# Down-projection slots with two neighbouring rows per partition, and attention queries in reverse order

## The edit

A down slot is loaded so that partition p holds the neighbouring rows 2p and 2p + 1 of its 256, one run of 8 KB in place of two of 4 KB. The product that writes the activations puts even and odd hidden units of each 256 apart, so that the turned activations stand in the order of the rows; the matmuls stay as they were.

The queries are written backwards within each block of 128 (the copy out of PSUM reads with step -1), so that the Hankel bias fits them as it was loaded: it goes straight into its buffer, the exchange matrix, its load, its matmuls and the four copies behind them fall away, and the causal mask is mirrored. The attention output is put back in order where it is copied and split, again by backward reads of PSUM. The bias load is issued after chunk 1, as its new buffer held first adaLN weights.

```diff
@@ constants @@
-C_ID, C_TRI, C_ONE, C_IOTA, C_THR, C_PAIR, C_FLIP, C_QUAD = 0, 128, 256, 384, 448, 452, 454, 582
+C_ID, C_TRI, C_ONE, C_IOTA, C_THR, C_PAIR, C_QUAD = 0, 128, 256, 384, 448, 452, 454
-FLIP_AFTER = 6
+BIAS_AFTER = 1
@@ -139,6 +139,14 @@
 def dap(ap, offset, dims):
 
     return bass.AP(tensor=ap.tensor, offset=ap.offset + offset, ap=dims)
+
+
+def backward(ap, blocks):
+
+    dims = [list(ap.ap[0])]
+    if blocks > T:
+        dims.append([T * P, blocks // T])
+    return bass.AP(tensor=ap.tensor, offset=ap.offset + P - 1, ap=dims + [[P, T], [-1, P]])
 
 
 def block_kernel(nc, x, c, w_ada, b_ada, norm1_g, norm2_g, w_in, conv_w, conv_b, w_out_conv,
@@ -424,12 +429,12 @@
                     sp.dma_start(expert[n][:, :], w_gate_up[0, e, P * j:P * j + P, :]).then_inc(slot_landed[n], 16)
                 else:
                     d = (j - UP_SLOTS) * 2 * P
-                    src = w_down[0, e, d:d + 2 * P, :].rearrange("(k p) n -> p k n", p=P)
-                    sp.dma_start(expert[n][:, :].rearrange("p (k n) -> p k n", k=2), src).then_inc(slot_landed[n], 16)
+                    src = w_down[0, e, d:d + 2 * P, :].rearrange("(p k) n -> p (k n)", k=2)
+                    sp.dma_start(expert[n][:, :], src).then_inc(slot_landed[n], 16)
 
             for t in range(T):
                 sp.dma_start(x_sb[:, t, :], x_dram[t]).then_inc(x_landed, 16)
-            sp.dma_start(cst[:, :], consts[:, 0:C_FLIP]).then_inc(rows_landed, 16)
+            sp.dma_start(cst[:, :], consts[:, 0:NCONST]).then_inc(rows_landed, 16)
 
             def ada_half(half):
 
@@ -450,7 +455,6 @@
 
                         sp.dma_start(table, rel_bias_table).then_inc(bias_in, 16)
                         sp.dma_start(hot, buckets).then_inc(bias_in, 16)
-                        sp.dma_start(flip, consts[:, C_FLIP:C_FLIP + 128]).then_inc(bias_in, 16)
                     if n == 1:
 
                         sp.wait_ge(bada_cleared, 1)
@@ -557,10 +561,10 @@
 
             pool.wait_ge(sumsq, 2)
             root(stat[:, 2:4], stat[:, 0:2], D).then_inc(r_x_ready, 1)
-            pool.wait_ge(flip_read, 4)
-
-            nc.gpsimd.affine_select(out=bias_t, in_=bias_t, compare_op=ALU.is_ge, fill=MASKED, base=P,
-                                    pattern=[[0, H], [-1, S]], channel_multiplier=1).then_inc(bias_whole, 1)
+            pool.wait_ge(bias_back, 16)
+
+            nc.gpsimd.affine_select(out=bias_t, in_=bias_t, compare_op=ALU.is_ge, fill=MASKED, base=2 * P - 1,
+                                    pattern=[[0, H], [-1, S]], channel_multiplier=-1).then_inc(bias_whole, 1)
             for h in range(H):
                 pool.wait_ge(osq_done, h + 1)
                 if h >= 1:
@@ -590,7 +594,7 @@
             pe.wait_ge(rows_landed, 16 * 7)
             pe.transpose(ps[:, 7, 0:NVEC], rows, ident[0:NVEC, 0:NVEC]).then_inc(vec_turned, 1)
 
-            pe.wait_ge(bias_in, 48)
+            pe.wait_ge(bias_in, 32)
             pe.matmul(ps[0:H, 6, 0:384], table, hot, start=True, stop=True).then_inc(g_made, 1)
 
             for t in range(T):
@@ -710,7 +714,8 @@
                         pe.wait_ge(scores_read, n)
                     else:
 
-                        pe.wait_ge(flip_read, 4)
+                        wait_evacuated(pe, V0, 0)
+                        wait_evacuated(pe, V0, 1)
                     for m in range(2):
                         q, k = qT[HD * m:HD * m + HD, n, :], kT[HD * m:HD * m + HD, n, :]
                         pe.matmul(ps[:, 2 + m, 0:P], q[:, 0:P], k[:, 0:P], start=True, stop=True)
@@ -793,14 +798,6 @@
                     ada_first_chunk(1, 2 * n - 2)
                     ada_first_chunk(1, 2 * n - 1)
                 product(n)
-                if n == FLIP_AFTER:
-
-                    wait_evacuated(pe, V0, 0)
-                    wait_evacuated(pe, V0, 1)
-                    pe.wait_ge(bias_back, 16)
-                    for b in range(4):
-                        pe.matmul(ps[:, 2 + b, :], flip, hankel[:, 2 * b:2 * b + 2, :], start=True,
-                                  stop=True).then_inc(flip_done, 1)
                 for kind, step in AFTER.get(n, []):
                     if kind == "att":
                         attention(step)
@@ -1014,7 +1011,8 @@
                 wait_product(act, p, h)
                 if p in (Q0, Q1):
                     first = 4 * (p == Q1) + 2 * h
-                    ins = act.activation(qT[:, first:first + 2, :], pair, ACT.Copy, scale=HD ** -0.5)
+                    ins = act.activation(qT[:, first:first + 2, :].rearrange("p b (t n) -> p b t n", t=T),
+                                         backward(src, 2 * T), ACT.Copy, scale=HD ** -0.5)
                 elif p in (K0, K1):
                     first = 4 * (p == K1) + 2 * h
                     ins = act.activation(kT[:, first:first + 2, :], pair, ACT.Copy)
@@ -1054,14 +1052,12 @@
                     act.activation(junk[:, P:P + 1], junk[:, 0:1], ACT.Copy).then_inc(osq_done, 1)
                 if 3 <= n <= H + 2:
                     act.wait_ge(o_turned, n - 2)
-                    act.activation(o_hi[:, n - 3, :], ps[:, 7, 0:S], ACT.Copy, scale=sub[:, 0:1]).then_inc(oT_hi, 1)
+                    act.activation(o_hi[:, n - 3, :].rearrange("p (t n) -> p t n", t=T), backward(ps[:, 7, 0:S], T),
+                                   ACT.Copy, scale=sub[:, 0:1]).then_inc(oT_hi, 1)
 
             split(0)
             h_parts(0)
 
-            act.wait_ge(bias_out, 16)
-            act.wait_ge(ada_used, 4)
-            act.dma_start(hankel, dap(scratch, 0, [[1, P], [384, H], [1, S]])).then_inc(bias_back, 16)
             split(1)
 
             for g in range(4):
@@ -1077,13 +1073,11 @@
                     split(n + 2)
                 if n == 1:
                     h_parts(1)
-                if n == FLIP_AFTER:
-
-                    for b in range(4):
-                        act.wait_ge(flip_done, b + 1)
-                        act.activation(bias_t[:, 2 * b:2 * b + 2, :],
-                                       ps[:, 2 + b, :].rearrange("p (h n) -> p h n", h=2),
-                                       ACT.Copy).then_inc(flip_read, 1)
+                if n == BIAS_AFTER:
+
+                    act.wait_ge(bias_out, 16)
+                    act.wait_ge(ada_used, 5)
+                    act.dma_start(bias_t, dap(scratch, 0, [[1, P], [384, H], [1, S]])).then_inc(bias_back, 16)
                 for kind, step in AFTER.get(n, []):
                     if kind == "att":
                         attention(step)
@@ -1268,8 +1262,10 @@
 
                     h = n - 3
                     v.wait_ge(oT_hi, h + 1)
-                    v.scalar_tensor_tensor(out=o_lo[:, h, :], in0=ps[:, 7, 0:S], scalar=sub[:, 0:1],
-                                           in1=o_hi[:, h, :], op0=ALU.mult, op1=ALU.subtract).then_inc(oT_ready, 1)
+                    v.scalar_tensor_tensor(out=o_lo[:, h, :].rearrange("p (t n) -> p t n", t=T),
+                                           in0=backward(ps[:, 7, 0:S], T), scalar=sub[:, 0:1],
+                                           in1=o_hi[:, h, :].rearrange("p (t n) -> p t n", t=T),
+                                           op0=ALU.mult, op1=ALU.subtract).then_inc(oT_ready, 1)
                 if n < H:
                     v.wait_ge(exp_done, n + 1)
                     own.done(v.reciprocal(inv, sums))
@@ -1581,7 +1577,9 @@
                     own.done(v.scalar_tensor_tensor(out=lin, in0=lin, scalar=1.0, in1=glu, op0=ALU.add, op1=ALU.mult))
                     own.wait()
                     v.wait_ge(sig_ready, i + 1)
-                    v.tensor_tensor(act_sb, lin, sig, ALU.mult).then_inc(act_ready, 1)
+                    v.tensor_tensor(act_sb.rearrange("p (j c n) -> p j n c", j=2, c=2),
+                                    lin.rearrange("p (j n c) -> p j n c", j=2, c=2),
+                                    sig.rearrange("p (j n c) -> p j n c", j=2, c=2), ALU.mult).then_inc(act_ready, 1)
                     if p == 0:
                         accumulate(m)
                     if not (last and p == 1):
```

More of the change, by code:

```diff
@@ L65 @@
 M_SH1, M_SC1, M_SH2, M_SC2 = 0, 8, 24, 32
-C_ID, C_TRI, C_ONE, C_IOTA, C_THR, C_PAIR, C_FLIP, C_QUAD = 0, 128, 256, 384, 448, 452, 454, 582
+C_ID, C_TRI, C_ONE, C_IOTA, C_THR, C_PAIR, C_QUAD = 0, 128, 256, 384, 448, 452, 454
 NCONST = 454
-NDRAM = 582 + 32
+NDRAM = 454 + 32
 NSMALL = 1300
@@ L221, in block_kernel @@
         v_sb = r_v[:, :].rearrange("p (t n) -> p t n", t=T)
-        hankel = r_gb[:, :].rearrange("p (h n) -> p h n", h=H)
         glu, lin, sig, act_sb = (r_v[:, 512 * n:512 * n + 512] for n in range(4))
@@ L232, in block_kernel @@
         cu = r_cu[:, 0:1032].rearrange("p (k n) -> p k n", k=KC)
-        flip = r_conv[:, 0:128]
         hot = r_conv[0:NB, 128:512]
@@ L322, in block_kernel @@
         csig_ready = sem("csig_ready")
-        g_made, g_ready, flip_done, flip_read, bias_whole = (sem("g_made"), sem("g_ready"), sem("flip_done"),
```

(3 more changed lines are left out.)

## The program it belongs to

```python
def diff_attention(q, k, v, lam, rel_table):          # 8 heads, 2 x 64 wide, 256 positions
    rel = q_pos[:, None] - k_pos[None, :]
    bias = rel_table[t5_bucket(jnp.maximum(rel, 0))]  # (q, k, head), a function of q - k alone
    logits = jnp.einsum('bqhmd,bkhmd->bmhqk', q_blk, k) * scale + bias
    logits = jnp.where(rel >= 0, logits, neg)
    probs = jax.nn.softmax(logits, axis=-1)
    attn = probs[:, 0] - lam * probs[:, 1]
    return jnp.einsum('bhqk,bkhe->bqhe', attn, v)

def moe(...):                                          # for each expert e that has tokens
    gu = jnp.dot(xb, w_gate_up[e]) + b_gate_up[e]      # (tokens, 2048), w_gate_up[e] 1024 x 2048
    glu = jnp.minimum(gu[:, ::2], 7.0)
    lin = jnp.clip(gu[:, 1::2], -7.0, 7.0)
    act = glu * jax.nn.sigmoid(1.702 * glu) * (lin + 1.0)
    y = jnp.dot(act, w_down[e]) + b_down[e]            # w_down[e] 1024 x 1024
```

## Where the time went without the edit

| | |
|---|---|
| time before, median of 3 runs | 1251.48 us (1251.11 to 1257.21) |
| the profiled execution: own time, span | 1253.27 us, 1251.4 us |
| PE (TensorE) busy, DVE (VectorE), ACT (ScalarE) | 1161.3 us (93%), 435.1 us (35%), 213.4 us (17%) |
| bytes moved, mean rate over the span | 471.38 MB, 377 GB/s |
| packets: all, under 8 KB | 101798, 66954 |
| rate per fortieth of the span, from the twelfth on | mostly 417 to 419 GB/s |
| loads of gate-up slots, down slots | 256 of 1024 KB, 128 of 1024 KB |

### Profiler output for the unedited kernel

One profiled execution on the slowest core, in us unless ns is written; L12 is line 12 of the kernel. 1 busy time (PEld: TensorE's weight loads), 2 busy tenths in 40 slices (PEclk: granted clock), 3 DMA queues, 4 the chain that ended last, 5 costly groups with the idle time before them and its releaser, 6 DMA issues.

```text
span 1251.4 us, 16035 instructions
## 1 busy us (share of the span) xinstructions
PE 1161.3 (93%) x6019; PEld 536.2 (43%) x6019; DVE 435.1 (35%) x822; ACT 213.4 (17%) x343; POOL 20.8 (2%) x41
## 2 busy tenths in 40 slices
PE   3999999998999998989898989999999989999996
PEld 1777889995333333323232333333333323223232
DVE  3327765674323322222223232323322222323223
ACT  4245644442000100000000000000100000000001
POOL 0000110001000000000000000000000000000000
PEclk8899999998999999999998999999999999999999
DMA  9987756588999999999999999999999999999995
GB/s 331 370 307 278 244 206 203 202 338 315 384 417 418 417 418 418 418 418 418 418 418 418 418 418 418 391 419 418 417 418 418 418 417 418 418 418 418 418 417 214
DMA packets 101798, 471.38 MB, mean 377 GB/s; under 512 B 8921, under 2 KB 10282, under 8 KB 66954
## 3 DMA queue, kind: packets, MB, share of 16 engines
q1 hardware_dynamic: 98696, 468.31, 93.4%
q10 hardware_dynamic: 3074, 2.68, 0.7%
HBM read 469.89 MB, written 1.06 MB: 376 GB/s over the span
## 4 chain that ended last, share of the span: by engine, by line
PE 56%; DMA 26%; SPq 13%; DVE 2%; ACT 2%; issue 2%; DVEq 0%; POOL 0%; POOLq 0%; ACTq 0%
DMA expert<-in_w_gate_up 23%; PE ps L909 16%; PE ps L698 15%; PE ps L945 11%; SPq L424 8%; PE ps L881 4%; SPq L428 4%; PE ps L854 3%; DMA stage<-in_w_in 1%; PE ps L836 1%; PE ps L614 1%; SPq L445 1%; PE ps L929 1%; ACT r_work L1149 1%; DMA ada_first<-in_w_ada 1%
## 5 line engine op out<-in xcount | busy, mean ns | idle before, releaser
L909 PE MATMUL ps<-expert,r_work 128*64 128x512 f32 x2048 | 465.4, 605 | 44.2 <-DMA expert<-in_w_gate_up 43.4
L909 PEld LDWEIGHTS ps<-expert,r_work 128*64 128x64 f32 x2048 | 143.2, 139 | 351.9 <-issue 260.6
L945 PE MATMUL ps<-expert,r_work 128*64 128x512 f32 x1024 | 226.8, 595 | 11.5 <-ACT r_work L1149 11.5
L1575 DVE TENSOR_SCALAR r_v<-ps 128x512 f32<-128x512 f32 x32 | 22.1, 692 | 457.5 <-PE ps L909 457.5
L1145 ACT ACTIVATE r_v<-r_v 128x512 f32<-128x512 f32 x32 | 20.2, 630 | 741.6 <-DVE r_v L1575 741.6
L945 PEld LDWEIGHTS ps<-expert,r_work 128*64 128x64 f32 x1024 | 77.6, 137 | 140.1 <-issue 131.8
L698 PE MATMUL ps<-x_hi,w_hi 128*128 128x256 f32 x352 | 103.0, 293 | 8.7 <-DVE x_lo L1242 8.7
L1248 DVE TENSOR_TENSOR w_lo<-stage,w_hi 128x2048 fp32r<-128x2048 f32 x36 | 82.4, 2290 | 72.4 <-ACT w_hi L1007 72.4
L698 PE MATMUL ps<-x_lo,w_hi 128*128 128x256 f32 x352 | 101.0, 287 | 0.0
L698 PE MATMUL ps<-x_hi,w_lo 128*128 128x256 f32 x352 | 100.9, 287 | 0.0
L1595 DVE TENSOR_TENSOR r_work<-ps,r_gb 64x512 f32<-64x512 f32 x64 | 44.1, 688 | 150.5 <-PE ps L945 150.0
(11 more groups left out here) (209 smaller groups left out, 848.7 us busy)
## 6 DMA issues: line engine op xcount, KB each, us to landing
expert<-in_w_gate_up SPq DMA_DIRECT2D x256, 1024.0 KB, 20.5
expert<-in_w_down SPq DMA_DIRECT2D x128, 1024.0 KB, 21.5
stage<-in_w_in SPq DMA_DIRECT2D x26, 1024.0 KB, 5.5
stage<-in_w_ada SPq DMA_DIRECT2D x16, 1024.0 KB, 7.0
ada_first<-in_w_ada SPq DMA_DIRECT2D x16, 512.0 KB, 12.2
stage<-in_w_o_attn SPq DMA_DIRECT2D x4, 1024.0 KB, 5.7
stage<-in_w_merge SPq DMA_DIRECT2D x4, 1024.0 KB, 5.3
stage<-in_w_out_conv SPq DMA_DIRECT2D x2, 1024.0 KB, 5.3
```

The source lines that it names most:

```text
L909: mm = pe.matmul(ps[CAP * g:CAP * g + CAP, j, :], xg[:, 2 * (k % 4) + k // 4, :], buf[:, col:col + 512], start=False, stop=(k == KD - 1))
L945: mm = pe.matmul(ps[CAP * half:CAP * half + CAP, 6, :], aT[:, ch, CAP * g:CAP * g + CAP], expert[n][:, 1024 * (q % 2) + 512 * half:1024 * ...
```

## Measured

The kernel now needs 1.3% less time.

| | before | after |
|---|---|---|
| device time, median | 1251.76 us (1251.11 to 1257.21) | 1236.74 us (1235.04 to 1236.90) |
| ratio | | 0.9867, 95% interval 0.9839 to 0.9896 |
| span of the profiled execution | 1251.4 us | 1234.8 us |

A forecast was written before the change was run, and what follows sets the result against it. The prediction took the DMA rate to bound the expert stage and so set the end. Its sum was 1251.5 - 9.0 (down slots) - 3.4 (exchange matmuls) = 1239.1 us; it predicted 1239.5 us, range 1235.5 to 1246.5 us.

The forecast's parts named there:

- this step: Expert stage: down slots in 8 KB runs move at 421.5, not 410 GB/s, saving 0.28 us per expert, about 9.0 us.
- its stretches of 4 KB packets: Expert stage before the change: stretches of packets under 8 KB, the down rows, move 411 and 409 GB/s.
- The exchange matmuls: Front, 85.5 to about 89.1 us, TensorE full: eight records go, about 3.4 us saved, later slot releases move up.
- the bias load: Front: 1 MB load issued some 20 us later, among the weight chunks, needed near 89 us; counted as nothing.
- its strided write: Expert stage, product of the activations: long-stride write expected to stay at 0.69 us, no growth.
- The rival of the forecast: Strided writes and backward reads at half speed: product adds 22 us, front some 6 us, about 1258 us; slower: 0.03.
- the sum of the forecast: Whole kernel: 1251.5 - 9.0 - 3.4 = 1239.1 us, nothing counted for bias load, strided product or backward reads.

## Review

### Why the saving was larger than forecast, point by point

Main cause. The expert stage is bound by the rate of the DMA, and two neighbouring rows per partition, 8 KB in one run, raise that rate while down slots move: the stretches of 4 KB packets ran at 411 and 409 GB/s, and with 8 KB packets alone it is 421 to 422 GB/s. With the down slots alone changed, the kernel took 1243.97 us against 1252.14 us, and the 31 experts from the first to the last product of activations 897.6 us against 907.2 us. The forecast had this step and nearly its size: 9.0 us for 32 experts, 8.6 us of them for 31, and 9.6 us measured over 31. It read the price a little low, as its stretches of 4 KB packets were not pure: by the packet counts 769 of 947 and 858 of 992 packets, 77% and 86% of the bytes, were 4 KB. Told per packet, a transfer engine spent 4096 B / (410 / 16 GB/s) = 160 ns on one of 4 KB and 8192 B / (421.5 / 16 GB/s) = 311 ns on one of 8 KB, so each packet less saved about 9 ns of an engine, by this estimate from the rates. The 9.6 us over 31 experts with 512 packets less each give 9.7 ns, by another estimate. That the number of packets is what counts is argued from these rates; no run kept packets of 4 KB with the rows in the new order.

The Trainium skill (DMA: Bandwidth & Descriptors, Why small descriptors are slow (HBM only)) gives a fixed overhead of about 3 bus cycles per packet of 32-byte beats. An estimate from it for these packets is 131/128 against 259/256 cycles, 1.2% faster. The traces agree with a cost per packet and show a larger one, 2.8%, and the measurement decides.

The exchange matmuls. They were forecast at 3.4 us, which is right: the interval that held them shrank from 11.24 to 7.80 us, and it was 7.80 or 7.81 us in every kernel without them and 11.23 or 11.24 us in every one with them.

The step that failed is the bias load, the 1 MB of relative bias that comes back from DRAM. The forecast had it issued some 20 us later and counted that as nothing, because it is not needed until 89 us. What it was moved away from was not looked at: issued at 24.6 us, it shared a DMA at a busy share of 1.05 with the adaLN weights and chunk 3, for which ScalarE waited until 49.6 us and TensorE behind it. With the load moved and all else as in the kernel before, the end of routing came 2.8 us earlier (298.9 against 301.7 us) and the kernel took 1.3 us less; put back to its early place in the changed kernel, the routing ended 2.6 us later (297.0 against 294.4 us) and the kernel took 3.6 us more.

Part of these differences is the start. The executions came to the split of weight chunk 2 on VectorE within 1.8 us of each other (39.9 to 41.7 us), whatever the place of the load. Counted from there to the split of chunk 5, every kernel with the load late took 23.7 us. The kernel before and the one with the down slots alone changed, both with the load early, took 27.2 and 27.1 us, so the early load cost them 3.5 us. TensorE paid twice there: it stood idle for 2.0 us between 55 and 60 us, and its granted clock then read 0.83 over 55 to 65 us in the kernel before, while in the changed one it stayed at 1.00 (with the down slots alone changed, 1.9 us idle, then 0.92 and 0.74):

```profile
55.00:60.00 5.00, 2.97 (x21) 2.38 (x14) 3.70 (x4) 3.04 (x4) 0.00 (x0) 0.83 1.03 401
60.00:65.00 5.00, 5.00 (x37) 4.91 (x35) 0.36 (x1) 0.60 (x1) 0.00 (x0) 0.83 1.03 403
```

In the changed kernel with the load early, which came 1.3 us later to the split of chunk 2, TensorE idled for 0.8 us only, the clock did not fall, and the load cost 0.8 us:

```profile
55.00:60.00 5.00, 4.17 (x31) 2.81 (x31) 3.70 (x5) 3.15 (x4) 0.00 (x0) 1.00 1.03 401
```

So the price depends on the start, as far as three executions show it. Of the whole time it is 1.3 us by one pair of medians, 3.6 us by the other, and 1.9 us if the changed kernel with its product written plainly, which has the same front, stands for the changed one.

The product of the activations. The forecast let its strided write cost no more than before, which was wrong: it went from 0.69 to 1.06 us. The stride-2 read in the profile was no guide to a write whose neighbours lie 512 B apart. The rival of the forecast had such a growth, at half speed and 22 us in sum with a poor overlap; it was 11.7 us in sum and the overlap was good. So it changed next to nothing in the time, as the sum of the forecast had it but not for its reason: TensorE has slack behind a DMA that sets the pace, and with the product written plainly the experts took 897.1 us and not 897.6 us. TensorE spent 43.4 us waiting for weights before and 35.0 us after, and it now waits 7.1 us for the product. The Trainium skill (SBUF — State Buffer, Specifications (TRN2)) says that full bandwidth needs at least two hits per 16-byte line and that each step to a new line costs; here every element written goes to another line than the last one, and the trace agrees with 1.06 against 0.69 us.

The sum. The forecast had 9.0 us for the down slots, 3.4 us for the exchange and nothing for the load, 12.4 us together. By medians the kernel before took 1252.14 us, with the down slots changed 1243.97 us, with the exchange gone and the queries reversed as well 1240.33 us, and with the load late 1236.74 us: 8.2, 3.6 and 3.6 us, 15.4 us together, against 15.0 us by the medians of before and after taken side by side. Each of the three medians of changed kernels rests on four runs that spread over 2 to 3 us, so the single terms are rough (the interval of the first is 5.5 to 10.0 us). In the two profiles the terms are 9.6 us for the expert stage, 3.4 us for the exchange, 3.5 us for the load with the fall of the clock, and 0.5 us of luck in the start; 0.3 us were lost behind the last product, and the spans differ by 16.6 us. Why the cycles at 1.2 GHz last longer in some executions was not tried.

### What to carry to other kernels

Where transfers set the pace, read the rate in stretches of one kind of packet: two rates at the same busy share price a longer run directly, and here the price of 8.6 us for 31 experts came out at 9.6 us. An engine that is given more work there, 0.37 us in each of 32 experts, cost next to nothing here (0.5 us in 897 us), as TensorE waited 43.4 us for data and the additions were 11.7 us in sum. And when a transfer moves in time, count both places: the deadline at the new one, and whose data it stood in front of at the old one.

### What was not expected of the hardware

- A VectorE product of 128x512 float32 took 1.06 us when its output alternated between places 512 B apart, against 0.69 us written contiguously. ScalarE copies and VectorE operations that read PSUM with step -1 took what forward reads took (598 against 597 ns, 458 against 456 ns, 483 against 484 ns).
- An idle time of 2.0 us of TensorE was followed by a stretch at a granted clock of 0.83, one of 0.8 us by none. After the pauses of the routing, 3 us in sum, with identical instructions ahead, the engine was back at 2.4 GHz before 300 us in one execution and after 305 us in another, with 3 us between the two from the end of routing to the first product of activations.
